# The residual kept with its features on partitions, and cached keys and values stored by place in a block, in a hybrid decoder layer

## The diff under test

1. `dTc` is laid out by place in a block, then sequence, then block. The copies out of PSUM write it so (within a piece, neighbouring positions go 1 KB apart), and the `compress` products read 256 neighbouring elements for a given place.
2. The input `x` is loaded to other places (`xt`, `xst`), once the scores of the second turn are made, and turned to `hT` (features on partitions) during the second turn and just after it (`x_flips`, 9 groups; `x_column` copies them out on ScalarE).
3. The first residual is added in `hT`, with no transposes back. ScalarE squares each tile of it, GpSimd sums the first seven squares (`square_sum`), and a product with ones sums over partitions. The root is taken on all 544 columns. VectorE and ScalarE make the features and their split straight from `hT`.
4. The first up tile is written out in its own order: all products with the rounded features first, tile by tile, then those with the rest (`opening_high`, `opening_low`).
5. The first `w_out` tiles are loaded after the first `compress` of the second turn and rounded in its course. A small logarithm ahead of two roots makes ScalarE load that table early. `raw_output(0)` moves forward on VectorE. Loops of SyncE and GpSimd over `w_out` are written out.
6. The second residual is added in `hT` as well and turned after that; ScalarE and VectorE copy the result out and SyncE stores it.

The core of the diff (names and small waits left out; blank lines too, and 8 blanks of indentation):

```diff
-dTc = [at(4096 * kv, SPT, PAST) for kv in range(2)]
+dTc = [at(4096 * kv, CST, SPT, PAST // CST) for kv in range(2)]
...
+xt, xst = at(8192, QT, D), at(12288, D, rows=NS)
+hT = at(14000, KD, TOK)
+hsq = [zf[:, n * TOK:(n + 1) * TOK] for n in range(2)]
+hacc, hrs = zf[:, 2 * TOK:3 * TOK], zf[:, 3 * TOK:4 * TOK]
+stmp = [at(18352, NS), zf[:, 1088:1088 + NS]]
...
     half = slice(w // 3 * 512, (w // 3 + 1) * 512)
-    return dTs[:, s, half] if w % 3 == 2 else dTc[w % 3][:, s, half]
+    blocks = slice(w // 3 * 32, (w // 3 + 1) * 32)
+    return dTs[:, s, half] if w % 3 == 2 else dTc[w % 3][:, :, s, blocks].rearrange("p j m -> p m j")
+def piece_source(p):
+    b = bank[piece_bank(p)][:, :]
+    return b if p % 7 == 6 or p % 7 % 3 == 2 else b.rearrange("p (m j) -> p m j", j=CST)
...
-    sp.wait_ge(da_pe, 10 * (TURNS - 1) + 5)
-    sp.dma_start(x[:, 0:QT, :], A["x_prompt"].rearrange("b (t p) d -> (b p) t d", p=P)).then_inc(ld_x, 16)
...
+    sp.dma_start(xt, A["x_prompt"].rearrange("b (t p) d -> (b p) t d", p=P)).then_inc(ld_x, 16)
+    sp.dma_start(xst, A["x_sample"].rearrange("b t d -> (b t) d")).then_inc(ld_x, 16)
+    sp.wait_ge(da_pe, 10 * (TURNS - 1) + 2)
+    for n in range(KD):
...
+        pool.wait_ge(mx_act, TILES + 4 + n)
+        pool.tensor_tensor(hacc, hsq[0] if n == 1 else hacc, hsq[n % 2], ALU.add).then_inc(vm_ok, 1)
+    for n in range(KD):
+        pool.wait_ge(w_high_ok, n + 1)
+        pool.tensor_tensor(rounded(w_low[n % 2]), w_raw[n % 2], high_part(w_high[n % 2]), ALU.subtract).then_inc(w_split, 1)
+        if n >= 3:
+            if n > 3:
+                pool.wait_ge(vm_ok, NB + n - 3)
+            square_sum(n - 2)
+    pool.wait_ge(vm_ok, NB + KD - 3)
+    square_sum(KD - 2)
     def up_rest(n):
...
+    for s in range(2):
+        pool.wait_ge(y_ok[s], H)
+    src, dst = per_seq(hT[:, :, SEQ:TOK]), per_seq(feat[:, :, SEQ:TOK])
+    pool.tensor_tensor(dst, src, spread(gain[:, :, 1:SEQS], TS), ALU.mult).then_inc(vm_ok, 1)
+    pool.wait_ge(mx_act, TILES + 4 + KD)
+    pool.wait_ge(vm_ok, NB + KD - 1)
+    pool.tensor_tensor(feat[:, :, SEQ:TOK], feat[:, :, SEQ:TOK], among(hrs[:, SEQ:TOK], KD), ALU.mult).then_inc(vm_ok, 1)
+    pool.wait_ge(vm_ok, NB + KD)
+    pool.tensor_tensor(dst, dst, spread(mod[:, 3 * KD:4 * KD, 1:SEQS], TS), ALU.add).then_inc(vm_ok, 1)
...
+    def x_flips(k):
+        if k in (2, 3):
+            pe.wait_ge(dt_act, TURNED + k - 1)
+        if k < KD:
+            for t in range(QT):
+                last = flip(x_turned(k)[:, t * P:(t + 1) * P], xt[:, t, k * P:(k + 1) * P])
+        else:
+            for c in range(KD):
+                last = flip(x_turned(k)[:, c * NS:(c + 1) * NS], xst[:, c * P:(c + 1) * P], NS)
+        last.then_inc(dt_out, 1)
...
-        blocks = [lambda part, j: dTc[0][part, :, j::CST], lambda part, j: dTc[1][part, :, j::CST]]
+        blocks = [lambda part, j: dTc[0][part, j], lambda part, j: dTc[1][part, j]]
...
+        if not following:
+            pe.wait_ge(ld_x, 32)
+            x_flips(0)
+            x_flips(1)
...
         last.then_inc(da_pe, 1)
         pieces(22, PIECES)
+        if not following:
+            x_flips(2)
         pe.wait_ge(da_dve, u * 12 + 11)
...
+    x_flips(3)
     pe.wait_ge(da_dve, 12 * TURNS)
-    flip(bank[1][:, 0:P], dacc[:, P:2 * P]).then_inc(mx_t, 1)
...
+    for k in range(4, KD + 1):
+        x_flips(k)
...
     pe.wait_ge(fl_ok, 9)
     for n in range(KD):
-        product(0, n, lambda: result_flips(0, n - 1) if n else None)
-    result_flips(0, KD - 1)
-    pe.wait_ge(res_ok[0], KD)
-    pe.wait_ge(res_ok[1], KD)
-    norm_transposes(1)
-    norm_columns(1, 5, KD)
...
+        product(0, n, lambda: None)
+    for src, ready, at_least in ((hacc, vm_ok, NB + KD - 2), (hsq[1], mx_act, TILES + 3 + KD)):
+        pe.wait_ge(ready, at_least)
+        for half in (slice(0, HALF), slice(HALF, TOK)):
+            last = pe.matmul(span[2][:, half], ones, src[:, half], start=(src is hacc), stop=(src is not hacc),
+                             skip_group_check=True)
+    last.then_inc(ss_out, 1)
...
+    def opening_high(k, half):
+        for j in range(2):
+            w = slice(k * P, (k + 1) * P)
+            for part, first in ((u_high, k == 0), (u_low, False)):
+                pe.matmul(span[j][:, half], rounded(part[0][j][:, w]), rounded(qk[:, k, half]),
+                          start=first, stop=False, skip_group_check=True)
+    def opening_low(k):
+        for j in range(2):
+            w = slice(k * P, (k + 1) * P)
+            for half in halves:
+                last = pe.matmul(span[j][:, half], rounded(u_high[0][j][:, w]), rounded(feat[:, k, half]),
+                                 start=False, stop=(k == KD - 1), skip_group_check=True)
+            if k == KD - 1:
+                last.then_inc(u_out, 1)
+    pe.wait_ge(u_split, 2)
+    for k in range(2):
+        pe.wait_ge(fh_ok, 9 + k + 1)
+        opening_high(k, halves[0])
+    pe.wait_ge(fh_ok, 9 + 3)
+    for k in range(2):
+        opening_high(k, halves[1])
+    for k in range(2, KD):
+        pe.wait_ge(fh_ok, 9 + k + 2)
+        for half in halves:
+            opening_high(k, half)
+    for k in range(KD):
+        pe.wait_ge(fl_ok, 9 + k + 2)
+        opening_low(k)
...
+    def x_column(k):
+        a.wait_ge(dt_out, TURNS * PIECES + k + 1)
+        if k < KD:
+            a.activation(hT[:, k, 0:SEQ], x_turned(k), ACT.Copy).then_inc(dt_act, 1)
+        else:
+            a.activation(hT[:, :, SEQ:TOK], x_turned(k).rearrange("p (k n) -> p k n", k=KD), ACT.Copy).then_inc(dt_act, 1)
...
+            x_column(0)
+            x_column(1)
...
-    a.wait_ge(mx_t, TURNS + 1)
-    a.dma_start(x[0:NS, QT, :], A["x_sample"].rearrange("b t d -> (b t) d")).then_inc(ld_x, 16)
-    root(ors, bank[4][:, 0:NS], 1.0 / (G * R * DH)).then_inc(mx_act, 1)
...
+    def squared(n):
+        a.wait_ge(y_ok[n % 2], n // 2 + 1)
+        if n >= 2:
+            a.wait_ge(vm_ok, NB + max(n - 2, 1))
+        a.activation(hsq[n % 2], hT[:, n, :], ACT.Square).then_inc(mx_act, 1)
+    x_column(2)
+    rounded_out(0)
+    rounded_out(1)
+    x_column(3)
+    a.activation(dsm[:, 8:9], eps, ACT.Ln)
+    a.wait_ge(mx_t, TURNS + 1)
+    root(ors, bank[4][:, 0:NS], 1.0 / (G * R * DH)).then_inc(mx_act, 1)
+    rounded_features(KD, KD + 1)
+    for k in range(4, KD + 1):
+        x_column(k)
+    for n in range(2, KD):
+        rounded_out(n)
+        squared(n - 2)
...
     rounded_up(0)
-    a.wait_ge(res_ok[0], KD)
-    a.wait_ge(res_ok[1], KD)
-    norm_roots(1)
-    norm(1)
-    rounded_features(1, 0, KD + 1)
+    squared(KD - 2)
+    a.activation(dsm[:, 8:9], eps, ACT.Ln)
+    squared(KD - 1)
+    a.wait_ge(ss_out, 2)
+    root(hrs, span[2], 1.0 / D).then_inc(mx_act, 1)
+    for k in range(KD):
+        if k == 2:
+            a.wait_ge(vm_ok, NB + KD + 1)
+            a.activation(rounded(qk[:, :, SEQ:TOK]), feat[:, :, SEQ:TOK], ACT.Copy).then_inc(fh_ok, 1)
+        a.wait_ge(feat_ok, 6 + k + 1)
+        a.activation(rounded(qk[:, k, 0:SEQ]), feat[:, k, 0:SEQ], ACT.Identity, bias=mod[:, 3 * KD + k, 0:1]).then_inc(fh_ok, 1)
...
+    def turned_out(n):
+        a.wait_ge(yt_out, n + 1)
+        a.activation(hT[:, n, 0:SEQ], bank[4 + n % 2][:, :], ACT.Copy).then_inc(res_ok[n % 2], 1)
...
+        if not following:
+            v.wait_ge(mx_t, 1)
+            raw_output(0)
...
...
-            v.tensor_scalar(yT[:, s, 0:SEQ], span[s][:, 0:SEQ], m[:, 0:1], None, ALU.mult).then_inc(y_ok[s], 1)
-            v.tensor_tensor(per_seq(yT[:, s, SEQ:TOK]), per_seq(span[s][:, SEQ:TOK]),
-                            spread(m[:, 1:SEQS], TS), ALU.mult).then_inc(y_ok[s], 1)
-            v.wait_ge(yt_out, done + 1)
-            col = slice(n * P, (n + 1) * P)
-            xp = x[:, 0:QT, col]
-            v.tensor_tensor(xp, bank[4 + s][:, :].rearrange("p (t c) -> p t c", t=QT), xp,
-                            ALU.add).then_inc(res_ok[s], 1)
-            xs = x[0:NS, QT, col]
-            v.tensor_tensor(xs, bank[6 + s][0:NS, 0:P], xs, ALU.add).then_inc(res_ok[s], 1)
...
+        s = n % 2
+        v.wait_ge(y_out, KD * first + n + 1)
+        behind(v, y_ok[1 - s], H * first + (n + 1) // 2)
+        m = mod[:, (2 + 3 * first) * KD + n, :]
+        steps.mark(v.tensor_tensor(per_seq(stmp[first]), per_seq(span[s][:, SEQ:TOK]), spread(m[:, 1:SEQS], TS), ALU.mult))
+        steps.mark(v.scalar_tensor_tensor(out=hT[:, n, 0:SEQ], in0=span[s][:, 0:SEQ], scalar=m[:, 0:1], in1=hT[:, n, 0:SEQ],
+                                          op0=ALU.mult, op1=ALU.add))
+        steps.settle()
+        v.tensor_tensor(hT[:, n, SEQ:TOK], hT[:, n, SEQ:TOK], stmp[first], ALU.add).then_inc(y_ok[s], 1)
...
+    v.scalar_tensor_tensor(out=gain[:, :, :], in0=mod[:, 4 * KD:5 * KD, :], scalar=1.0,
+                           in1=spread(cols[:, KD:2 * KD], SEQS), op0=ALU.add, op1=ALU.mult)
+    v.wait_ge(dt_act, TURNED + KD + 1)
+    for n in range(KD):
+        residual(0, n)
```

(8 more changed lines are left out.)

135 lines of the change are left out of this document (62 added, 73 removed).

## The program it belongs to

```python
h = rms(x, norm1) * (1 + sc1) + sh1          # adaLN shift, scale and gate come from c
z = h @ w_in                                 # 2856 columns for two head groups
o_g = gated linear attention of z
# native sparse attention of z; for the samples over keys and values in the paged cache:
def compress(rows, w):                       # rows (B, L, G, DH), 16 positions a block
    r = rows.reshape(B, n16, 16, G, DH)
    blocks = concatenate([r[:, :-1], r[:, 1:]], axis=2)      # 32 positions
    return einsum('bnjgd,jde->bnge', blocks, w)
o_n = gates * (compressed, selected and window branch)
mix = concatenate([o_g, o_n]) @ w_out
x = x + g1 * mix                             # first residual
h2 = rms(x, norm2) * (1 + sc2) + sh2
u = h2 @ w_up                                # 2816 columns, then a causal conv of width 3
y = (gelu(conv(u)) * (h2 @ w_gate)) @ w_down
x = x + g2 * y                               # second residual, the output
```

## Where the time went without the edit

| | |
|---|---|
| median of 3 runs | 1114.57 us (1114.16 to 1116.84) |
| the profiled execution | 1114.52 us |
| its span, first to last instruction | 1112.8 us |
| TensorE matmul busy | 994.3 us (89%) |
| VectorE, ScalarE, GpSimd busy | 354.1, 330.5, 262.9 us |
| mean granted clock of TensorE | 0.924 |
| DMA, mean | 105 GB/s |

### One profiled run, no edit

The page is one execution under the profiler, slowest core; times in us unless marked ns, Lnnn a source line. Parts: engine busy times, 40 slices in busy tenths (PEclk is TensorE's granted clock), DMA queues, the critical chain, the costliest instruction groups (busy, mean ns, idle before and its releaser), DMA issues.

```text
span 1112.8 us, 16520 instructions
## 1 busy us (share of the span) xinstructions
PE 994.3 (89%) x6673; PEld 757.7 (68%) x6673; DVE 354.1 (32%) x847; ACT 330.5 (30%) x685; POOL 262.9 (24%) x197
## 2 busy tenths in 40 slices
PE   3899999899976898698794992899999999999998
PEld 1444445356646444545543992899999999999998
DVE  2200615123465787423214124122322322310101
ACT  3100134020232577424303115333333333411120
POOL 0000000000508000330150340444343433442440
PEclk9999989899775799889896897899999999999999
DMA  9940224333284100562324240232323323324240
GB/s 333 336 181 1 75 76 157 146 116 116 99 216 110 41 1 1 171 209 66 96 76 129 76 114 0 58 92 79 96 79 93 94 78 95 104 70 115 74 124 21
DMA packets 129147, 117.24 MB, mean 105 GB/s; under 512 B 13853, under 2 KB 107610, under 8 KB 128842
## 3 DMA queue, kind: packets, MB, share of 16 engines
q1 hardware_dynamic: 124304, 100.51, 29.4%
q0 software_dynamic: 4720, 15.55, 4.5%
q10 hardware_dynamic: 48, 0.13, 0.0%
HBM read 110.88 MB, written 9.45 MB: 108 GB/s over the span
## 4 chain that ended last, share of the span: by engine, by line
PE 78%; issue 6%; DMA 5%; DVE 4%; ACT 3%; SPq 2%; POOL 1%; POOLq 1%; DVEq 0%; ACTq 0%
PE bank L1312 13%; PE bank L1313 13%; PE bank L1314 13%; PE bank L847 10%; PE bank L779 6%; PE bank L851 6%; PE bank L1061 4%; DMA z<-in_w_ada_dram 2%; PE bank L820 2%; PE bank L1148 2%; PE bank L1118 2%; DMA ring<-in_w_in_dram 1%; DMA ring<-in_w_ada_dram 1%; PE bank L950 1%; PE bank L866 1%
## 5 line engine op out<-in xcount | busy, mean ns | idle before, releaser
L1312 PE MATMUL bank<-qk_r,ring_r 128*128 128x272 f32 x704 | 203.7, 289 | 8.3 <-POOL feat_r L760 8.3
L1313 PE MATMUL bank<-feat_r,ring_r 128*128 128x272 f32 x704 | 203.7, 289 | 0.0
L1314 PE MATMUL bank<-qk_r,ring_r 128*128 128x272 f32 x704 | 203.1, 289 | 0.0
L755 POOL TENSOR_TENSOR ring_r<-ring,ring_r 128x1024 fp32r<-128x1024 f32 x44 | 105.2, 2393 | 150.3 <-ACT ring_r L1632 150.3
L1312 PEld LDWEIGHTS bank<-qk_r,ring_r 128*128 128x128 f32 x704 | 133.0, 189 | 8.5 <-POOL feat_r L760 8.5
L1314 PEld LDWEIGHTS bank<-qk_r,ring_r 128*128 128x128 f32 x704 | 133.2, 189 | 0.0
L1313 PEld LDWEIGHTS bank<-feat_r,ring_r 128*128 128x128 f32 x704 | 132.7, 188 | 0.0
L847 PE MATMUL bank<-ring,feat 128*128 128x512 f32 (+1 forms) x256 | 109.1, 586 | 2.6 <-DMA ring<-in_w_in_dram 2.6
L847 PEld LDWEIGHTS bank<-ring,feat 128*128 128x128 f32 x256 | 52.6, 210 | 56.3 <-issue 47.8
L742 POOL DMA_DIRECT2D z<-in_cache_kv_dram x64 | 34.3, 536 | 179.8 <-DVE feat L2042 92.8
L779 PE MATMUL bank<-cs,room 128*128 128x128 f32 (+3 forms) x253 | 41.1, 308 | 39.8 <-DVE room L1711 13.6
(11 more groups left out here) (372 smaller groups left out, 1818.4 us busy)
## 6 DMA issues: line engine op xcount, KB each, us to landing
ring<-in_w_ada_dram SPq DMA_DIRECT2D x10, 2048.0 KB, 8.6
ring<-in_w_up_dram SPq DMA_DIRECT2D x22, 512.0 KB, 3.9
ring<-in_w_gate_dram SPq DMA_DIRECT2D x22, 512.0 KB, 3.8
ring<-in_w_in_dram SPq DMA_DIRECT2D x4, 2048.0 KB, 10.4
room<-in_cache_kv_dram SPq DMA_DIRECT2D x32, 192.0 KB, 3.0
ring<-in_cache_kv_dram SPq DMA_DIRECT2D x32, 192.0 KB, 3.3
z<-in_w_ada_dram SPq DMA_DIRECT2D x2, 2048.0 KB, 19.9
z<-in_cache_kv_dram POOLq DMA_DIRECT2D x64, 64.0 KB, 2.7
```

The costliest lines, as they stand in the source:

```text
L755: pool.tensor_tensor(rounded(low), low, high_part(high), ALU.subtract).then_inc(u_split, 1)
L1312: pe.matmul(dst, rounded(high), rounded(x_high), start=first, stop=False)
L1313: pe.matmul(dst, rounded(high), rounded(x_low), start=False, stop=False)
L1314: return pe.matmul(dst, rounded(low), rounded(x_high), start=False, stop=last)
```

## Forecast, written ahead of the run

TensorE was taken as the bound, with matmuls under way for 994.3 of 1112.8 us. Savings of 14.0 + 10.3 + 2.9 + 2.9 + 3.6 + 22.3 = 56.0 us from 1114.5 gave 1058.5 us, range 1051 to 1072.

## Timing with the edit

Faster: a run takes 4.3% less time than it did.

The changed kernel takes 1069.15 us (median of 4 runs, 1065.09 to 1069.91) against 1115.7 for the kernel before (4 runs, 1114.16 to 1119.11). The ratio is 0.9571, 95% interval 0.9537 to 0.9605: faster by 4.3%. The profiled execution took 1065.09 us, 1.7 of them outside its span of 1063.4, and it is the fastest of the four. The forecast was 1058.5, in a range of 1051 to 1072.

The account below looks back on a forecast made before the run.

Parts of the forecast that it names:

- part 1: Compressed branch of both decode turns: reading neighbouring elements doubles the matmul rate, saving 14.0 us, then 10.3 us.
- Rival (b): Compression matmuls: the stride is not the cause and they stay at 0.218 us; 1083 us, chance 0.07.
- The copies, taken at nothing: Copies filling `dTc`: scattered writes cost 0; other bound, doubled copies, 9.6 us in the first turn plus 0 to 4 before.
- rival (a): Copies filling `dTc`: the scattered writes cost 5 to 14 us, giving 1064 to 1072 us; chance 0.20.
- the sign that I named for failure: First decode turn: the prediction fails if ScalarE's copies pace it.
- The row that I relied on: VectorE copies: 28 elements 64 bytes apart take 180 ns, 32 neighbours 184, so lone accesses were taken to cost nothing.
- The second turn's wait for values: Second decode turn: values arrive 38.6 us after `v_free`, so products wait 3.7 us and the turn saves 10.3 us.
- part 2: Turning `x` during decode: first output product starts 2.9 us earlier, and another 2.9 us is saved by fuller clock.
- part 3: Output projection: without transposes back, seven products save 0.52 us each, 3.6 us, if GpSimd keeps up.
- rival (c): Another engine paces the new stages, values land later or the opening starves: 3 to 10 us, 1062 to 1068; chance 0.13.
- part 4: Second norm, last output product to end of first up tile: 21.5 us against 43.9, saving 22.3, bounds 20.5 to 23.5.
- the narrower 1052 to 1063 that I thought likeliest: Whole kernel: the forecast's own band in us, chance 0.56.

Follow-up runs that it names:

- a2: Changed kernel with only the old `dTc` layout restored, so the compression reads with its stride again: 1084.8 us, ratio 0.9696 to the kernel before.
- a3: Changed kernel with copies out of PSUM that write runs of 32 neighbours and read PSUM with the stride: 1063.73 us, ratio 0.9503 to the kernel before.
- a4: Changed kernel with SyncE instead of GpSimd issuing the second turn's value loads of the last sequence: 1064.44 us, ratio 0.9519 to the kernel before.
- b1: Changed kernel with both copies that write runs of 32 and SyncE issuing the last sequence's value loads: 1059.92 us, ratio 0.9510 to the kernel before.
- c2: Changed kernel with run-writing copies and SyncE's value loads, measured beside the unaltered changed kernel on one chip: 1057.7 us, ratio 0.9479 to the kernel before.
- b3: Changed kernel with the first up tile in ordinary order, waiting for all nine feature tiles and rests: 1077.17 us, ratio 0.9613 to the kernel before.
- b4: Changed kernel without the two one-column logarithms that load ScalarE's table ahead of the two norms: 1064.46 us, ratio 0.9559 to the kernel before.
- c1: Changed kernel run again unaltered, beside the version with run-writing copies and SyncE's value loads: 1066.89 us, ratio 0.9561 to the kernel before.
- a1: Changed kernel run again unaltered, as a control: 1068.16 us, ratio 0.9535 to the kernel before.
- the combined version: Changed kernel with run-writing copies and SyncE issuing the last sequence's value loads, run twice: 1059.92 and 1057.7 us.

## Review

### Why the prediction held, step by step

- **What bounds the kernel, and the compression (part 1).** Right: the pitch of the matmuls went from 0.218 to 0.111 us (0.1075 forecast), and a2 shows that the stride alone does it. Rival (b) is out. The compression with its waits shrank by 13.6 us in the first turn.
- **The copies, taken at nothing (part 1).** This is the step that failed. The scattered copies take 0.43 us more on ScalarE, and TensorE waits 6.9 us for them in the first turn instead of 2.0. In return 2.1 us of waiting for keys are gone. The turn saved 11.05 us of the 14.0 forecast: 0.4 of the rest is the pitch, and 2.6 lie behind the compression, in the stretch that the copies pace (38.5 us instead of 35.9). a3 prices the write at 3.2 to 4.0. It is rival (a), below the 5 us that I gave as its low end, and the sign that I named for failure, ScalarE's copies pacing the first turn, did come in part. The copies made before the first turn cost nothing that shows: the turn starts 26.3 to 28.0 us after ScalarE's first of them with the scattered write, and 24.2 to 27.6 without it. The rule of the Trainium skill, page "Advanced Engine Details and Errata", section "Memory Cachelines" (accesses that meet each 16-byte line of SBUF only once lose speed), names no direction; for the writes of these copies the traces agree with it (1.03 us against 0.60), and I had set the row above it. The row that I relied on showed strided reads of 28 elements. It said nothing about writes, and a3 confirms it for what it does say: reads with 64 bytes between elements cost nothing on these engines.
- **The second turn's wait for values (part 1).** Right in mechanism and size: 3.70 us of wait, and the values 38.6 us after the first turn's last product (539.0 to 577.65). The turn gained 8.95 instead of 10.3, because after the wait the products ran at half clock (1.34 us more), which I had not counted. That the wait caps the gain, a3 shows (faster copies, the turn as long), and a4, b1 and c2 without the wait.
- **Start of the output projection and its clock (part 2).** Together 6.1 us against 5.8. The split was off. The start came 2.2 us earlier than forecast, as the ones product took 1.08 us in place of 1.92 and the 24 transposes 3.87 where I had taken 5.0. And the first product still ran at half clock for 3.8 us. In a2, a3, a4, b1, b3, b4, c1 and c2 it ran at full clock from its first record and was taken after 6.4 us instead of 8.1 to 8.2, so there 2.6 of the 2.9 us are saved. Of the three executions of the changed kernel two lost this (the profile above and a1). These two had the longest waits for values (3.70 and 3.72 us; 3.24 to 3.33 in a3, b3, b4 and c1), and a4 and the combined version, which have no such wait, never lost it. That the wait decides it is argued from this order alone.
- **No transposes back (part 3).** 3.95 against 3.6. GpSimd kept up: 2.41 us for a split of 1024 columns (2.8 estimated) and 1.36 for a sum of squares (1.5). No product waited for it, so rival (c) is out for that stage.
- **The second norm (part 4).** 21.5 against 22.3, within its bounds of 20.5 to 23.5. The first up product came 8.9 us after the last output product was taken instead of 7.5; the tile ended after 22.4 instead of 21.5. Of these 1.4 us 0.7 lie in one small step of VectorE, L2314: 1.10 us here, 0.19 for the tiles before it. It ended at 642.15, and a split of GpSimd that had begun before it ended at 642.09. In all ten executions with this step it takes 1.09 to 1.11 us and ends within 0.1 us of that split. Two steps of VectorE beside the same split kept their lengths (L2310 0.19, L2311 0.74), and no run moves the split away, so GpSimd as the cause is likely but not shown. The rest of the 1.4 us is in handovers and in ScalarE's rounding (0.72 instead of 0.53). The size was helped by the clock: in the profile above and in a1 the piece took 22.4 and 22.5 us, but 23.4 to 23.7 in c1, a2, a3, a4, b1, b4 and c2, where the opening ran at half clock for longer (0.53 granted in its first 5.9 us in c1, 0.74 in its first 6.0 here). That is 20.2 to 20.5 us saved, at the lower bound. The two executions that were quick here are those whose first output product was slow.
- **The sum.** 51.3 us from the first turn on against 56.0 (633.3 - 582.0), 46.5 by the medians. Against the forecast 3.0 are missing in the first turn (2.6 by the copies), 2.0 in the first output product (1.7 of it half clock), 1.3 in the value products at half clock and 0.8 in the norm; 2.3 were gained in the start of the output projection and 0.3 in part 3. The rest of the difference to the medians is the time before the first turn, which varies by up to 11 us between executions and which no step of the forecast is about. The median of 1069.15 lies above the narrower 1052 to 1063 that I thought likeliest, in the 1064 to 1072 of rival (a). Rival (a) names the step that failed, but its price was 3 to 4 us and not 5 to 14: that the time falls into its band is by luck, as half clock and the late start make up the rest.

### What to carry to other kernels

When a layout moves a stride from one engine to another, ask of each access whether it reads or writes: here TensorE lost half its rate and ScalarE 0.43 us a copy by a stride, while a strided read of PSUM cost ScalarE and VectorE nothing (float32, 512 elements a copy). So let the copy out of PSUM take the stride on its reading side. When a stage gets faster, look for the loads whose issue is paced by an engine and not by the stage (9.9 us for a sequence here): they end as late as before, the stage runs into them, and here TensorE paid again in clock behind the wait (1.34 us). And when work is put off until all its inputs are there, count the clock too: in b3 the 96 products behind the longer wait took 3 us more than at full clock.
